# A quarter fold made in the input projection, four column tiles ahead, and queries and keys split in parts

### What does this kernel compute?

```python
h = layer_norm(concat([meta, x]), ln0_g, ln0_b)
u = h @ w_in                                  # (2064, 1024) @ (1024, 3328)
q, k, v, uf, ug = split(u, [512, 640, 768, 1280])
attn = windowed_attention(q, k, v, sink)      # 8 heads of 64, 2 kv heads, +-128 tokens, ALiBi
four = real(fft2(uf.reshape(L, 4, 128), axes=(positions, channels), norm='ortho'))
gates = sigmoid(ug + b_gate)
mix = (gates[0] * (attn @ w_attn_o) + gates[1] * (four @ w_four_o)) @ w_out
h = layer_norm(ALPHA * h + mix, ln1_g, ln1_b)
h = layer_norm(ALPHA * h + expert_choice_moe(h), ln2_g, ln2_b)   # 16 experts, 258 tokens each
```

### What was edited?

In the input projection, four column tiles instead of two are projected between the token tiles, in pieces of one chunk, up to two pieces behind each token tile, with each piece stored by itself. The four tiles of Fourier features are folded twice by VectorE before they are stored, into four families of 517 or fewer rows (even and odd parts of the added and of the subtracted halves). Each table of the position transform then holds 5 tiles of 104 positions, and a pass makes every second frequency: 4 passes of 260. In the middle stage table pieces are loaded as soon as a staging buffer is free, the queries of a tile are split in 4 parts and its keys in 2, each in a slot of its own, and the channel transform is in slots -1 to 8.

```diff
+AHEAD_COLS = 4
 def projections_ahead():
-    n = 0
+    pieces, n = AHEAD_COLS * CHUNKS, 0
     for t in range(N_TILES):
-        ahead = [n] if n < 2 * CHUNKS and last_tile_of(n // 2) < t else []
+        ready = AHEAD_COLS * len([c for c in range(CHUNKS) if last_tile_of(c) < t])
+        coming = AHEAD_COLS * len([c for c in range(CHUNKS) if last_tile_of(c) < t + 1])
+        upto = min(n + 2, ready, max(n, coming - AHEAD_COLS - 1)) if coming > ready else min(n + (2 if ready - n > 3 else 1), ready - 1)
+        ahead = range(n, max(n, upto))
         n += len(ahead)
         yield t, ahead
-    yield None, range(n, 2 * CHUNKS)
+    yield None, range(n, pieces)
...
+                def fold_features(j):
+                    n = j - F_TILE
+                    row, c, s = u_rows[j % 2], cos_half, sin_half[:]
+                    dve.wait_ge(evacuated, CHUNKS * (j + 1))
...
+                    ahead, mirror = row[:, 1:HALF + 1], row[:, L - HALF:][:, ::-1]
+                    dve.tensor_tensor(c[:, 1:], ahead, mirror, ALU.add).then_inc(halves_made, 1)
+                    dve.tensor_tensor(c[:, :1], row[:, :1], row[:, :1], ALU.add).then_inc(halves_made, 1)
+                    dve.tensor_tensor(s[:, 1:], ahead, mirror, ALU.subtract).then_inc(halves_made, 1)
+                    dve.wait_ge(halves_made, 3 * n + 3)
+                    for family, (x, first, op) in enumerate(((c, 0, ALU.add), (c, 0, ALU.subtract),
+                                                             (s, 1, ALU.subtract), (s, 1, ALU.add))):
+                        at = FAMILY_START[family] + first
+                        dve.tensor_tensor(row[:, at:at + QUARTER - first], x[:, first:QUARTER],
+                                          x[:, QUARTER + 1:HALF + 1 - first][:, ::-1], op).then_inc(folded, 1)
...
-FOLD_TILES, FOLD_ROWS = 9, 115
-HALF_ROWS = FOLD_TILES * FOLD_ROWS
-N_FREQ_CHUNKS, FREQ_CHUNK = 4, 260
+FOLD_TILES, FOLD_ROWS = 10, 104
+QUARTER_TILES = FOLD_TILES // 2
+N_FREQ_CHUNKS, FREQ_CHUNK = 2, 520
+PASSES, PASS_COLS = 2 * N_FREQ_CHUNKS, FREQ_CHUNK // 2
...
-FIRST_SLOT = -5
+FIRST_SLOT = -8
...
-SEQ_UNITS = 2 * N_FREQ_CHUNKS * N_FOURIER_GROUPS
-SEQ_STEPS = SEQ_UNITS * FOLD_TILES
-LAST_FOLD_SLOT = FOLD_UNITS // 2
-FIRST_SEQ_SLOT = LAST_FOLD_SLOT + 5
+SEQ_UNITS = 2 * PASSES * N_FOURIER_GROUPS
+SEQ_STEPS = SEQ_UNITS * QUARTER_TILES
+FIRST_FOLD_SLOT = -1
+LAST_FOLD_SLOT = FIRST_FOLD_SLOT + FOLD_UNITS // 2 - 1
+FIRST_SEQ_SLOT = LAST_FOLD_SLOT + 1
...
             def _(pool):
                     for i, slot in enumerate(piece_slots):
-                        if slot - SPLIT_LAG + 1 == n:
+                        if i < STAGED and n == FIRST_LOAD_SLOT + i // 2:
                             load_piece(i)
                         if slot + 1 == n:
                             table_low(i)
+                            if i + STAGED < PIECES:
+                                load_piece(i + STAGED)
...
             def _(pe):
-                            last = three_pass(pe, sums[:, u % 2, :K], fold_hi[:, j, part, cols], fold_lo[:, j, part, cols],
-                                              table_hi[:, part, j, :], table_lo[:, part, j, :], j == 0, j == J - 1)
+                            r = fold_rows(j)
+                            last = three_pass(pe, sums[:, u % 2, :K], fold_hi[:r, j, family, cols], fold_lo[:r, j, family, cols],
+                                              table_hi[:r, part, j, :], table_lo[:r, part, j, :], j == 0, j == J - 1)
...
             def _(act):
-                    if tile_at(n, -5):
-                        query_high(tile_at(n, -5))
-                    if tile_at(n, -4):
-                        key_high(tile_at(n, -4))
+                    for g in range(K_PARTS):
+                        if tile_at(n, -7 + g):
+                            key_high(tile_at(n, -7 + g), g)
+                    for part in range(Q_PARTS):
+                        if tile_at(n, -6 + part):
+                            query_high(tile_at(n, -6 + part), part)
```

More of the change, by code:

```diff
@@ L159, in input_projection @@
         u_stored = m.sems("u_stored", 2)
+        piece_stored = m.sems("piece_stored", CHUNKS)
+        halves_made = m.sem("halves_made")
+        folded = m.sem("folded")
         res_gains = m.sem("res_gains")
@@ L190, in store_u, with store_piece @@
                 def store_u(j, slot):
-                    ahead = isinstance(j, int) and j < 2
-                    sp.wait_ge(evacuated, 2 * CHUNKS if ahead else CHUNKS * j + CHUNKS)
-                    sp.dma_start(u_t[ds(P * j, P), :], u_out[:, slot, :]).then_inc(u_stored[slot], 16)
+                    if isinstance(j, int) and j in FOURIER_TILES:
+                        sp.wait_ge(folded, 6 * (j - F_TILE + 1))
+                    else:
+                        sp.wait_ge(evacuated, CHUNKS * j + CHUNKS)
+                    sp.dma_start(u_t[ds(P * j, P), :], u_rows[slot]).then_inc(u_stored[slot], 16)
+                def store_piece(n):
+                    c, j = divmod(n, AHEAD_COLS)
+                    sp.wait_ge(evacuated, n + 1)
+                    sp.dma_start(u_t[P * j:P * (j + 1), CHUNK * c:CHUNK * (c + 1)], piece_place(n)
+                                 ).then_inc(piece_stored[n % CHUNKS], 16)
                 load_x(0, 0, free=False)
@@ L200, in _ @@
                 load_w(1, 1, free=False)
[L201 to L204, removed]
-                for s in range(2):
-                    load_w(s + 2, s)
-                    store_u(s, s)
-                with sp.Fori(1, IN_TILES // 2 - 1) as i:
+                waiting = []
+                for t, ahead in projections_ahead():
+                    if t is not None and t + 2 < N_TILES:
+                        load_x(t + 2, t % 2)
+                    if t in (0, 1):
+                        load_w(t + 2, t)
+                    for n in waiting:
+                        store_piece(n)
+                    waiting = ahead
+                for s in range(2):
+                    load_w(AHEAD_COLS + s, s)
+                for n in waiting:
+                    store_piece(n)
+                for j in range(AHEAD_COLS, FOURIER_TILES.stop):
+                    load_w(j + 2, j % 2)
+                    store_u(j, j % 2)
+                with sp.Fori(FOURIER_TILES.stop // 2, IN_TILES // 2 - 1) as i:
                     for s in range(2):
@@ L214, in _ @@
                 for s in range(2):
-                    sp.wait_ge(u_stored[s], 16 * (IN_TILES // 2))
+                    sp.wait_ge(u_stored[s], 16 * (IN_TILES - AHEAD_COLS) // 2)
+                for c in range(CHUNKS):
+                    sp.wait_ge(piece_stored[c], 16 * AHEAD_COLS)
             @block.gpsimd
@@ L281, in split_hi, with weight_hi @@
                     act.activation(h_hi[:, :, ds(start_of(t), n)], h_full[:, slot, :, :n], ACT.Copy).then_inc(hi_made, 1)
-                def weight_hi(j, slot, round_, free=True):
+                def weight_hi(j, slot, round_):
                     act.wait_ge(w_loaded[slot], 16 * (round_ + 1))
-                    if isinstance(j, int) and j == 2:
-                        act.wait_ge(proj_done, 2 * CHUNKS - 1)
-                    elif free:
+                    at = slot
+                    if isinstance(j, int) and j < AHEAD_COLS:
+                        at = j
+                    elif isinstance(j, int) and j < AHEAD_COLS + 2:
+                        act.wait_ge(proj_done, AHEAD_COLS * (CHUNKS - 1) + slot + 1)
+                    else:
@@ L299, in evacuate @@
                 def evacuate(j, slot, round_):
-                    act.wait_ge(u_stored[slot], 16 * round_)
+                    if not isinstance(j, int) or j >= AHEAD_COLS + 2:
+                        act.wait_ge(u_stored[slot], 16 * (round_ - AHEAD_COLS // 2))
                     for c in range(CHUNKS):
-                        evacuate_chunk(CHUNKS * j + c, (CHUNKS * slot + c) % 4, slot, c)
+                        act.wait_ge(proj_done, CHUNKS * j + c + 1)
+                        if isinstance(j, int) and j == AHEAD_COLS:
+                            act.wait_ge(piece_stored[c], 16 * AHEAD_COLS)
+                        act.activation(u_rows[slot][:, c * CHUNK:(c + 1) * CHUNK], proj[:, (CHUNKS * slot + c) % 4, :CHUNK],
+                                       ACT.Copy).then_inc(evacuated, 1)
@@ L305, in _ @@
+                for j in range(2):
+                    weight_hi(j, j, 0)
                 act.wait_ge(gains_loaded, 16)
@@ L310, in _ @@
                     if t in (1, 2):
-                        weight_hi(t - 1, t - 1, 0, free=False)
+                        weight_hi(t + 1, t - 1, 1)
                     for n in ahead:
-                        evacuate_chunk(n, n % 4, n % 2, n // 2)
-                weight_hi(2, 0, 1)
-                with act.Fori(1, IN_TILES // 2 - 1) as i:
+                        evacuate_piece(n)
+                first_round, last_round = AHEAD_COLS // 2, IN_TILES // 2 - 1
```

(126 more changed lines are left out.)

219 lines of the change are left out of this document (105 added, 114 removed).

### What does the profiler show before the change?

One profiled execution on the slowest core, in us unless ns is written; L12 is line 12 of the kernel. 1 busy time (PEld: TensorE's weight loads), 2 busy tenths in 40 slices (PEclk: granted clock), 3 DMA queues, 4 the chain that ended last, 5 costly groups with the idle time before them and its releaser, 6 DMA issues. The chain is left out here.

```text
span 3471.9 us, 61036 instructions
## 1 busy us (share of the span) xinstructions
PE 3143.8 (91%) x24484; PEld 3072.0 (88%) x24484; DVE 1696.8 (49%) x3124; ACT 1369.4 (39%) x2323; POOL 758.6 (22%) x524
## 2 busy tenths in 40 slices
PE   6999999788977999956999999999999999999970
PEld 5899999778866888846999999999999999999970
DVE  6100000167855565555555555565555555555537
ACT  6211111167753433402444444444444444444422
POOL 1566200144421232221011110111011110111116
PEclk9999999888988999967999999999999999999995
DMA  3333322355644433324666666666566666666635
GB/s 116 130 132 124 95 73 73 107 115 125 143 125 147 127 112 114 119 76 121 193 188 181 198 193 194 192 180 199 189 198 188 191 191 202 190 178 201 192 91 208
DMA packets 494182, 530.18 MB, mean 153 GB/s; under 512 B 77136, under 2 KB 458976, under 8 KB 490000
## 3 DMA queue, kind: packets, MB, share of 16 engines
q1 hardware_dynamic: 410336, 432.49, 40.6%
q0 software_dynamic: 81328, 86.25, 9.7%
q10 hardware_dynamic: 2304, 8.39, 0.6%
HBM read 440.06 MB, written 86.66 MB: 152 GB/s over the span
## 5 line engine op out<-in xcount | busy, mean ns | idle before, releaser
L2080 DVE TENSOR_TENSOR moe_w_lo<-moe_stage,moe_w_hi 128x2048 fp32r<-128x2048 f32 (+1 forms) x320 | 651.2, 2075 | 332.5 <-ACT moe_w_hi L2023 331.7
L1931 PE MATMUL moe_sums<-moe_x_lo,moe_w_hi 128*128 128x258 f32 x3072 | 756.6, 284 | 0.9 <-DVE moe_x_lo L2096 0.9
L1932 PE MATMUL moe_sums<-moe_x_hi,moe_w_hi 128*128 128x258 f32 x3072 | 752.7, 282 | 0.0
L1931 PEld LDWEIGHTS moe_sums<-moe_x_lo,moe_w_hi 128*128 128x128 f32 x3072 | 583.8, 190 | 1.2 <-DVE moe_x_lo L2096 1.2
L1932 PEld LDWEIGHTS moe_sums<-moe_x_hi,moe_w_hi 128*128 128x128 f32 x3072 | 582.5, 190 | 0.0
L2023 ACT ACTIVATE moe_w_hi<-moe_stage 128x2048 fp32r<-128x2048 f32 (+1 forms) x320 | 539.2, 1731 | 22.5 <-DMA moe_stage<-in_w_e_down 14.0
L1936 PE MATMUL moe_sums<-moe_x_hi,moe_w_lo 128*128 128x258 f32 x3072 | 432.6, 283 | 0.0
L100 PE MATMUL inp_proj<-inp_h_hi,inp_w_lo 128*128 128x344 f32 x1248 | 403.0, 323 | 14.7 <-DVE inp_h_lo L357 11.9
L101 PE MATMUL inp_proj<-inp_h_lo,inp_w_hi 128*128 128x344 f32 x1248 | 402.4, 322 | 0.0
L102 PE MATMUL inp_proj<-inp_h_hi,inp_w_hi 128*128 128x344 f32 x1248 | 401.2, 322 | 0.0
L1936 PEld LDWEIGHTS moe_sums<-moe_x_hi,moe_w_lo 128*128 128x128 f32 x3072 | 395.2, 190 | 0.0
(11 more groups left out here) (220 smaller groups left out, 5788.5 us busy)
## 6 DMA issues: line engine op xcount, KB each, us to landing
moe_stage<-in_w_e_gate SPq DMA_DIRECT2D x96, 1024.0 KB, 5.1
moe_stage<-in_w_e_up SPq DMA_DIRECT2D x96, 1024.0 KB, 7.1
moe_stage<-in_w_e_down SPq DMA_DIRECT2D x128, 768.0 KB, 9.2
u_t<-inp_u_out SPq DMA_DIRECT2D x26, 1032.0 KB, 5.0
mrg_gate<-u_t SPq DMA_DIRECT2D x56, 256.0 KB, 3.2
inp_w_stage<-in_w_in SPq DMA_DIRECT2D x26, 512.0 KB, 6.1
mid_early_fold<-in_seq_dft POOLq DMA_DIRECT2D x24, 350.4 KB, 5.8
inp_x_in<-in_x SPq DMA_DIRECT2D x16, 512.0 KB, 3.4
```

The source lines that it names most:

```text
L1931: pe.matmul(out, w, x_lo[:, k, :], start=first and n == 0, stop=False)
L1932: pe.matmul(out, w, x_hi[:, k, :], start=False, stop=False)
L2080: dve.tensor_tensor(w_lo[:, s, :w], stage[:, s, :w], w_hi[:, s, :w].bitcast(F32), ALU.subtract).then_inc(w_lo_made, 1)
```

### What were the times without the change?

| what | before |
|---|---|
| time, median of 3 runs | 3476.73 us (3470.24 to 3482.84) |
| the profiled execution | 3473.56 us, span 3471.9 us |
| busy over the span: TensorE, VectorE, ScalarE, GpSimd | 91%, 49%, 39%, 22% |
| input projection | about 0 to 661 us |
| attention and Fourier mixing | about 661 to 1000 us |
| experts, last norm | the rest behind the merging, from about 1470 us |

### Faster or slower?

Run time stayed within half a per cent, down by 0.38%.

The kernel after the change takes 3459.55 us (median of 7 runs, 3456.36 to 3465.07) against 3472.24 us before (7 runs, 3468.98 to 3482.84): a ratio of 0.9962, with a 95% interval of 0.9948 to 0.9975. That is 13 us less; some 55 us less were forecast, with a range from 25 to 85. The profiled execution has a span of 3458.9 us.

A forecast was written before the change was run, and what follows sets the result against it. TensorE was taken to bound both changed stages, though not all the time, with VectorE becoming the limit in later attention slots. Sum: 3477 - 18 (projection) - 32 (slots) - 5 (start) = 3422 us, range 3392 to 3452.

The forecast's parts named there:

- The projection: Input projection: 19 pieces between the tiles instead of 10 move 34 us of matmuls into TensorE's gaps, 18 us less.
- A bound of 25 us: Input projection: the most that could be won, some 17 us idle up to 150 us and about 8 from the clock.
- The fold in that stage: Input projection: the fold joins a VectorE busy 5 us in 100, so it costs nothing there.
- The slots: Attention stage: 480 transform matmuls instead of 864 take 0.25 us off each of some 126 slots, 32 us.
- VectorE's limit: Attention stage, 930 to 980 us: VectorE is busy 1.74 us per 2.0 us slot, becoming the limit near 1.8 us.
- The split: Attention stage: VectorE and ScalarE get back in instructions of query parts what they lose in table pieces; no net time.
- The clock: Attention stage: thinner TensorE work may keep the clock low; earlier slots take 2.5 us at a clock of 0.89.
- its slow case: Attention stage: lower clock from fewer matmuls, slots 2.2 to 2.7 us, split queries hold up ScalarE; about 3515 us; slower: 0.04.
- The start of the stage: Attention stage's start: features no longer wait for their folding, TensorE busy 14 of 20 us; 5 us less.

### Why was the prediction wrong?

It named a range of 3392 to 3452 us around 3422, and the kernel took 3459.55 us. The direction was right, the size was not.

- **The projection, forecast at 18 us less.** Right in its mechanism, and 5 us small. The pieces of two more column tiles filled the idle time between the token tiles, and the last projection matmul begins at 637.3 us in place of 660.6, 23.3 us earlier. A bound of 25 us had been put up, 17 of idle time and 8 for the low clock; the 8 count the whole 50 us at a clock of 0.83, and over the 40.05 us in which TensorE was busy they are 6.8. Nearly all of the bound came back, as TensorE was busy throughout from 50 to 125 us and its clock stayed at 1.00 there.
- **The fold in that stage, forecast as free.** Right: VectorE's busy time rises from 5.27 to 17.60 us between 150 and 250 us, and TensorE makes 639 matmuls there against 638.
- **The slots, forecast at 0.25 us less each, 32 us in all.** This term of the sum failed, and the cause is the step of the next point. From first to last score the stage took 335.9 us against 324.4. From the ninth slot on (by VectorE's operations on the scores), a slot took 2.41 us against 2.27. The gain of the fewer matmuls itself was not overrated: with queries and keys whole again and all else of the change kept, the stretch took 269.9 us, 54.5 less than before, and a slot from the ninth on 1.88 us, close to the 1.8 us that had been forecast as VectorE's limit (it was busy 43.47 of 50 us). Some 12 of these 54.5 us came from the early table loads, which the prediction had left out; with them late again the stretch took 282.3 us.
- **The split, forecast as even.** This is the step that failed. The split of queries and keys was put at nothing, as VectorE and ScalarE would get back in instructions of query parts what they lose in table pieces. That weighs busy time alone, and what the split changed was a distance. Keys, queries and values of a tile have one raw buffer, refilled by one group of loads that waits until the last reader is done. Whole, the copies were read in one slot each, and the loads had 13.6 us until they were needed. In parts, the last query part of one tile stands only three slots ahead of the first key part of the next. In the tile looked at, the loads had 4.1 us and took 7.3. ScalarE waited 50 us in 15 tiles (66.0 less 15.9 at the start), TensorE behind it 57.9 us, and after the waits its clock was at the lower level for 3 to 7 us.
- **The clock, feared for the thinner TensorE work.** Not so. With just as few matmuls and no wait the clock was 0.97 to 1.00 from 740 to 930 us, above the 0.88 to 0.95 that the kernel before, with 864 of them, has there. In the changed kernel it fell behind TensorE's idle stretches of some 4 us, not with the lower number of matmuls. The prediction had a hold-up of ScalarE by the split queries in its slow case, but only beside a clock lowered by the fewer matmuls.
- **The start of the stage, forecast at 5 us less.** Near in sum, in two parts of opposite sign. From the last projection matmul to the first score it took 20.5 us against 15.7. TensorE's wait for the values is 16.4 us against 13.7. Rows of features of 1032 KB, loaded at the same time as the first tile, took 9.4 us to land against 5.5, so that crowded loads are the likely cause; no run took them apart. Another 2 us (3.8 from the first work on the values to the first score, against 1.7) hold steps of the channel transform that now stand ahead of that score. Behind it, where the wait of 3.5 us for folded features had been, the first eight slots took 25.3 us against 34.0 (between VectorE's operations on the first and the ninth score). Together that is 4 us less.

The main cause of the measured 13 us is thus a gain of 84 us nearly undone by a loss of 70. The changed kernel with whole queries and keys took 3389.98 us, 84 us under the kernel before on the same chip; the split takes 70 us of it back. With the split kept, and only keys, values and queries loaded and waited for each by itself, as soon as its own buffer was free, the kernel took 3405.65 us, so 54 of the 70 are the loads that came late. The other 16 are of the split in ways that no run took apart. In the kernel before, the split alone made it slower by 26 us, to 3500.03 us.

The Trainium skill, "Perfetto Trace Analysis", section "Optimization Strategy", says that the same gap coming back again and again on the engine that ought to be saturated can mean that there isn't enough room on the chip to allocate the next tile. The trace agrees: TensorE's gap of about 3.9 us comes 15 times, and the raw buffer of queries and keys is single. Here a second buffer was not needed, though: with the same buffers refilled each behind its own last reader, the wait for the denominators fell from 57.9 to 10.7 us.

### What carries over to other kernels?

When an operation on a single buffer is cut into parts over several steps, write down two distances and not only the busy time: from the last reader of one round to the first use of the next, and what the load between them takes. Here the first went from 13.6 to 4.1 us and the second was 7.3 us. Where there is one buffer only, let each load wait for the last reader of its own data, and each reader for its own load. And an in-order engine that waits early in its program holds up all that stands behind: a wait of ScalarE for keys of the next tile stopped the denominators of this one, and through them TensorE.

### What did the runs show of the hardware?

A wait of TensorE cost more than its own length. After an idle stretch of 3.87 us, matmuls ran at a granted clock of 0.50 from 852 to 856 us, 10 in 2 us against 18 at full clock. With the split kept and the loads made apart, the stretch from first to last score shrank by 58.2 us (335.9 to 277.7), while TensorE's wait for the denominators shrank by 47.2 us (57.9 to 10.7) and its clock, 0.80 to 0.87 between 700 and 930 us, was 1.00 there. Nor did the busy share of a longer stretch tell the clock: between 740 and 780 us the changed kernel kept TensorE busy for 31.51 of 40 us at a mean clock of 0.87, and the same kernel with keys, values and queries loaded apart for 33.69 us at 1.00. What differed were the idle stretches of some 4 us. The same split in the kernel before made TensorE wait 40.0 us in 14 places, 2.9 us each, and its clock stayed at 0.90 to 0.97 between 740 and 980 us.
